# One VectorE subtraction of 2048 columns per weight unit in place of two of 1024

**Trace summary.** One profiled execution on the slowest core, in us unless ns is written; L12 is line 12 of the kernel. 1 busy time (PEld: TensorE's weight loads), 2 busy tenths in 40 slices (PEclk: granted clock), 3 DMA queues, 4 the chain that ended last, 5 costly groups with the idle time before them and its releaser, 6 DMA issues.

```text
span 1936.4 us, 26759 instructions
## 1 busy us (share of the span) xinstructions
PE 1840.4 (95%) x9586; PEld 1547.5 (80%) x9586; DVE 1395.4 (72%) x1653; ACT 1218.9 (63%) x1536; POOL 30.2 (2%) x46
## 2 busy tenths in 40 slices
PE   6999988989999989879999999999999999999997
PEld 5887767979998769868878878788788787887885
DVE  3456756646565456558989899888898988989984
ACT  4455545555444365537777777676877777868773
POOL 5000000000000000000000000000000000000000
PEclk8989988999999999969999999999999999999999
DMA  9953233425555445319989899999899998999990
GB/s 226 243 207 120 88 109 122 139 93 176 191 194 188 130 156 182 114 46 327 353 320 369 315 359 358 329 351 363 319 363 320 364 348 324 367 347 331 354 330 25
DMA packets 245535, 482.34 MB, mean 249 GB/s; under 512 B 10522, under 2 KB 14746, under 8 KB 245472
## 3 DMA queue, kind: packets, MB, share of 16 engines
q1 hardware_dynamic: 242720, 474.25, 69.7%
q0 software_dynamic: 2752, 7.21, 2.4%
HBM read 477.23 MB, written 4.19 MB: 249 GB/s over the span
## 4 chain that ended last, share of the span: by engine, by line
PE 76%; DVE 9%; ACT 6%; issue 5%; DMA 3%; SPq 0%; ACTq 0%; DVEq 0%
PE ps L1486 19%; PE ps L1487 18%; PE ps L1491 18%; DVE wlo L908 4%; PE ps L1738 4%; PE ps L1745 4%; PE ps L1739 4%; DMA raw<-in_nsa_w_in_dram 3%; PE ps L1469 3%; ACT whi L568 3%; PE ps L1955 1%; PE ps L1956 1%; ACT xgh L862 1%; DVE sg L1027 1%; ACT sg L687 1%
## 5 line engine op out<-in xcount | busy, mean ns | idle before, releaser
L908 DVE TENSOR_TENSOR wlo<-raw,whi 128x1024 fp32r<-128x1024 f32 x906 | 1043.9, 1212 | 175.3 <-ACT whi L568 174.6
L568 ACT ACTIVATE whi<-raw 128x1024 fp32r<-128x1024 f32 x906 | 903.8, 1055 | 173.2 <-PE ps L1491 128.5
L1486 PE MATMUL ps<-whi,xgh 128*128 128x512 f32 x896 | 360.5, 402 | 4.6 <-ACT whi L568 4.6
L1487 PE MATMUL ps<-whi,xgl 128*128 128x512 f32 x896 | 355.2, 396 | 0.0
L1491 PE MATMUL ps<-wlo,xgh 128*128 128x512 f32 x896 | 282.2, 396 | 0.0
L1486 PE MATMUL ps<-whi,xh 128*128 128x512 f32 (+1 forms) x448 | 187.0, 419 | 29.2 <-issue 9.9
L1486 PEld LDWEIGHTS ps<-whi,xgh 128*128 128x128 f32 x896 | 169.0, 189 | 43.1 <-ACT whi L568 4.8
L1491 PEld LDWEIGHTS ps<-wlo,xgh 128*128 128x128 f32 x896 | 168.9, 188 | 40.7
L1487 PEld LDWEIGHTS ps<-whi,xgl 128*128 128x128 f32 x896 | 169.4, 189 | 37.6
L1487 PE MATMUL ps<-whi,xl 128*128 128x512 f32 (+1 forms) x448 | 181.4, 406 | 0.0
L1486 PE MATMUL ps<-whi,mTh 128*128 128x512 f32 x448 | 178.5, 398 | 0.0
(11 more groups left out here) (301 smaller groups left out, 1931.5 us busy)
## 6 DMA issues: line engine op xcount, KB each, us to landing
raw<-in_moe_w_dram SPq DMA_DIRECT2D x336, 1024.0 KB, 7.3
raw<-in_dense_w_dram SPq DMA_DIRECT2D x42, 1024.0 KB, 5.2
raw<-in_w_in_dram SPq DMA_DIRECT2D x24, 1024.0 KB, 5.2
raw<-in_nsa_w_in_dram SPq DMA_DIRECT2D x22, 1024.0 KB, 13.4
raw<-in_w_o_dram SPq DMA_DIRECT2D x8, 1024.0 KB, 5.7
raw<-in_ple_gate_w_dram SPq DMA_DIRECT2D x8, 1024.0 KB, 5.2
raw<-in_nsa_w_out_dram SPq DMA_DIRECT2D x4, 1024.0 KB, 5.0
bias_scratch<-revb POOLq DMA_DIRECT2D x1, 3072.0 KB, 37.2
```

Source lines behind the costliest of these rows:

```text
L568: AC(whi[:, v % SPL, c], raw[:, v % RAW, c], ACT.Copy).then_inc(high_done, 1)
L908: V.tensor_tensor(wlo[:, v % SPL, c], raw[:, v % RAW, c], whi[:, v % SPL, c].bitcast(F32), ALU.subtract).then_inc(low_done, 1)
L1486: mm(o, hi(k0 + k, T), wh[:, k, :], start=first and k == 0, stop=False)
L1487: mm(o, lo(k0 + k, T), wh[:, k, :], start=False, stop=False)
```

**Old kernel.**

- median of three runs: 1934.82 us (1933.3, 1934.82, 1937.71)
- span of the profiled execution: 1936.4 us
- TensorE busy with matmuls: 1840.4 us (95%)
- VectorE busy: 1395.4 us (72%)
- ScalarE busy: 1218.9 us (63%)
- HBM traffic: 477.23 MB read, 249 GB/s over the span
- chain of waits, by engine: TensorE 76%, VectorE 9%, ScalarE 6%, issue 5%, DMA 3%

**Reference program.**

```python
def swiglu(x, w1, w3, w2):
    return (jax.nn.silu(x @ w1) * (x @ w3)) @ w2
...
    for e in range(N_EXPERTS):
        out = out + combine[:, e:e + 1] * swiglu(xt, w1[e], w3[e], w2[e])
```

**Modification.** VectorE writes the low part of a whole unit with one instruction. It waits for both high halves of the unit first, and raises `low_done` by two at the end. ScalarE's halves, TensorE's waits and the DMA queue's waits stay as they are.

```diff
                     v = g.split
                     n = unit_columns(v, g.post)
-                    for half in range(2):
-                        dve.wait_ge(high_done, g.at(high_done, 2 * v + half + 1))
-                        c = slice(half * n // 2, (half + 1) * n // 2)
-                        V.tensor_tensor(wlo[:, v % SPL, c], raw[:, v % RAW, c], whi[:, v % SPL, c].bitcast(F32),
-                                        ALU.subtract).then_inc(low_done, 1)
+                    dve.wait_ge(high_done, g.at(high_done, 2 * v + 2))
+                    V.tensor_tensor(wlo[:, v % SPL, 0:n], raw[:, v % RAW, 0:n], whi[:, v % SPL, 0:n].bitcast(F32),
+                                    ALU.subtract).then_inc(low_done, 2)
                     g.split += 1
```

**Forecast.** The prediction took TensorE to bound the expert stage, over half the span. It added 5 us ahead of the experts and 2 us in their rounds, VectorE's saving nearly all off the path: likeliest 1942 us, between 1932 and 1956 us.

**Outcome.** The kernel now needs 2.0% more time.

The changed kernel takes 1973.45 us (median of four runs, 1970.03 to 1975.78) against 1935.42 us before (four runs, 1933.3 to 1937.71): a ratio of 1.0196, 95% interval 1.0184 to 1.0209, 38 us more. The profiled execution of after has a span of 1970.7 us, 34.3 us more than the 1936.4 us of before, and its own time is 1972.49 us. All times here are of fast executions, except that one of the fifteen runs of before beside the last two experiments was slow (2300.88 us, granted clock 0.738) and stands in their median of 1938.31 us, though in no ratio.

What follows compares the result with a forecast made beforehand.

Steps and rivals of the forecast that it cites:

- A lighter VectorE has little to give: Expert stage: TensorE bounds it, so saving about 0.08 us per unit, 36 us of VectorE time, is nearly all off the path.
- The low part starts 1.05 us later and ends about 1.0 us later: Units where VectorE waits for ScalarE: waiting for the second high half delays the low part's start 1.05 us, end about 1.0.
- Eight places ahead of the experts, at most 8 us, of which 5 count: Chain of waits passes such pairs eight times, six among gated attention blocks, near 72 and 700 us: at most 8, counted 5.
- Once in each expert round, at most 8 us, most of it hidden, since three units of buffers stand between; 2 us: Chain passes low halves once in each of eight expert rounds: at most 8 us, mostly hidden by buffers, counted 2 us.
- A wait for the low half itself, the thing that the prediction watched: Expert stage: what matters is whether a later low half is noticed; matmuls reading it had lost only 0.3 us.
- The strongest way to the other side: Where expert rounds meet, VectorE's saved 0.08 us per unit and earlier raw-buffer release shorten joints: near 1929 us; faster by over 0.2%: 0.14.

Runs made afterwards that it cites:

- the last two experiments: Against the kernel before, one instruction only for 37 of 42 units per expert round (1941.74 us), or only for 8 attention units (1948.2 us).

**Why the prediction was wrong.**

The forecast had the direction right (slower, 1942 us) and the size at a fifth: 7 us where 38 were measured. The main cause of the 38 us is the wait for the second high half, through VectorE's program order: VectorE begins a unit's low part about 1.0 us later, and the urgent work that stands behind the split begins that much later. TensorE waits for that work. With the wait alone put in, and the two short instructions kept, the kernel took 1977.21 us, ratio 1.0197, against 1.0196 for the whole change. Its trace holds falls of TensorE's clock, beside which four rounds are longer by 9.6 us in all, that the changed kernel's trace does not have; without them the wait alone costs some 30 us by estimate. The rest is near what a later signal for the first half cost by itself (5 us, below). (Each ratio is to runs of the kernel before that were taken beside it.)

- "A lighter VectorE has little to give": right. Its low parts got 29 us cheaper, and the dense feed-forward part, 42 merged units, took 245.67 us after and 245.69 us before.
- "The low part starts 1.05 us later and ends about 1.0 us later": right. In the attention the work behind a split starts 0.95 us later; ahead of the selection matrix, with which TensorE gathers the next expert's tokens, it is 1.10 us (1.21 us from the last high half to the selection before, 2.31 us after).
- "Eight places ahead of the experts, at most 8 us, of which 5 count": the mechanism was right, the term too small. The attention alone lost 7.8 us, close to 8 units times 0.95 us. With one instruction for those 8 units alone the kernel took 9.5 us more than before (ratio 1.0049), of which 6.9 us lay in the attention. Nothing was hidden there, since TensorE, VectorE and ScalarE pass the softmax round among themselves. Other stretches, up to the second expert's gather, lost another 10.9 us.
- "Once in each expert round, at most 8 us, most of it hidden, since three units of buffers stand between; 2 us": this step failed. Buffers hid the late weights (TensorE's matmuls waited 3.5 us for low halves in all); they did not hide what VectorE does next. Seven rounds lost 15.0 us, 2.1 us each, most of it at two places: the selection matrix (TensorE's wait for it rose from 2.2 to 12.0 us in all) and the low part of the expert's output (6.2 to 10.8 us). The place that the prediction counted, where the chain of waits passed through low halves at 1110.34 us, lies 14 us behind the selection. With the selection moved ahead of the splits, and every low half as late as in the change, the kernel took 1963.04 us (ratio 1.0130). With the four units ahead of the selection and the one ahead of the output in halves, 37 of 42 still merged and everything ahead of the experts as before, it took 1941.74 us (ratio 1.0022).
- A wait for the low half itself, the thing that the prediction watched, is small: with the two instructions and their waits kept and only the signal sent once per unit, the kernel took 1942.15 us, ratio 1.0026.
- What the prediction left out: where TensorE waits longer, its clock can fall. Around the first layer's embedding TensorE waited 2.59 us in place of 1.64 ahead of eight 128-column matmuls, and the eight then took 1.93 us in place of 1.09. The granted clock of that stretch was 0.96 before and 0.89 after, and TensorE's busy time for nearly the same matmuls rose by 2.7 us of the 3.6 us that were lost there.

The strongest way to the other side was that VectorE's saved time would shorten the places where rounds meet. The saving was real: eight halves in 9.17 us are 2.29 us a unit, three merged units in 6.70 us are 2.23 us, and 29.4 us over 453 units are 0.065 us a unit. It was outweighed by the 1.0 us at the start of each run of units. The Trainium skill, Perfetto Trace Analysis, section Optimizing Scalar/DVE Operations, puts the data-access overhead of one VectorE instruction on SBUF at some 60 ns; the trace agrees with 0.065 us. The same section of the Trainium skill says that if these engines "aren't saturated, but are causing bubbles on other engines, breaking up instructions may allow work to be completed sooner"; the runs agree, if the whole run is broken up. With everything ahead of the experts in halves, and in the experts only the last unit ahead of the selection and of the output, the seven rounds took 908.9 us, no less than with the change (908.6 us), though two falls of TensorE's clock are in that. With the three other units ahead of the selection halved too they took 897.5 us, against 893.6 before.

Open stays how the 10.9 us outside the attention and ahead of the second expert's gather split up. With all units ahead of the experts in halves that gather's result came at 973.0 us, as before (972.7) and not as with the change (991.4), so the merged units there cost the time. But the start of the kernel alone varies by 3.0 us between four traces of kernels that are alike up to there (first softmax exponential at 153.8 to 156.8 us), and the first embedding (3.6 us) and the mixers were not tried by themselves.

**What to carry to other kernels.**

Before two instructions that wait for two different signals are joined into one that waits for both, look at what stands next in the same engine's program, and at who waits for that: a buffer ring hides a late tile, but not late work behind it in the queue. In a run that the engine itself paces, the delay of the first instruction reaches the last one almost unchanged (1.01 us at the first, 1.10 us at the work behind the last), so the whole run has to be split again, or the urgent work moved ahead of it. A list of waits that shows a tile as never waited for says nothing about the work queued behind that tile.

**What the runs showed of the hardware.**

TensorE's clock fell to its lower level (1.2 of 2.4 GHz) after a short wait. In a kernel that merged all expert units but the last ahead of the selection and of the output, TensorE was idle for 0.93 us ahead of one gather, 32 matmuls of 128 columns; these came 0.11 us apart at first, 0.21 us apart 2.4 us later (granted clock 0.78 in the 10 us around), and the 512-column matmuls behind them 0.43 us apart in place of 0.23 until about 1107.3 us. In the changed kernel a wait of 1.22 us at the same place was followed by matmuls 0.11 us apart throughout, at a granted clock of 1.00, and no round of its trace was longer than 129.83 us. In the first kernel itself the same 0.93 us ahead of a later gather, at 1359 us, left the granted clock at 1.00. So the length of the wait alone does not tell whether the clock falls.
